# A two-layer decoder step: order of the first loads, of the last weight split and of the final store

## What was changed

SyncE issues weight chunk 0 first, then the residual in two halves with a semaphore each, then chunks 1 and 2; the page table is loaded behind the small weights. ScalarE splits chunk 0 ahead of the residual's blocks, and TensorE waits for each block's low part rather than for all eight. In each layer the high part of the next layer's chunk 2 moves ahead of the second normalization's scaling. VectorE makes `take_u(0)` and `take_u(1)` one behind the other, ahead of the wait for the small loads. The result is stored by pairs of blocks.

```diff
         def _(sp):
             for sig in chunk_in + [small_in]:
                 sig.begin(sp)
-            sp.dma_start(resv, xT).then_inc(x_in, 16)
-            sp.dma_start(table[:], page_table).then_inc(table_in, 16)
-
-            sp.wait_ge(table_in, 16)
...
                 for j in range(LEAD):
                     load_chunk(layer, j)
+                    if j == 0 and first:
+                        for half in range(2):
+                            blocks = slice(half * KD // 2, (half + 1) * KD // 2)
+                            sp.dma_start(resv[:, blocks], xT[:, blocks]).then_inc(x_in[half], 16)
                     if j == SLOTS - 1:
                         wait_alone(*x_ready(layer, 0))
                         small_in.up(sp.dma_start(sm[:], small[bass.ds(layer, 1)].rearrange("a p n -> p (a n)")))
                         if first:
+                            sp.dma_start(table[:], page_table).then_inc(table_in, 16)
                             load_past(layer)
+                            sp.wait_ge(table_in, 16)
...
-            sp.wait_ge(*x_ready(DEPTH - 1, 2 * KD))
-            sp.dma_start(yT, resv).then_inc(y_stored, 16)
-            sp.wait_ge(y_stored, 16)
+            for c in range(0, KD, 2):
+                sp.wait_ge(*x_ready(DEPTH - 1, KD + c + 2))
+                sp.dma_start(yT[:, c:c + 2], resv[:, c:c + 2]).then_inc(y_stored, 16)
+            sp.wait_ge(y_stored, 16 * KD // 2)
...
         def _(pe):
-            pe.wait_ge(first_lo, KD)
...
         def _(act):
-            act.wait_ge(x_in, 16)
-            for c in range(KD):
+
+            def first_high(c):
+                act.wait_ge(x_in[c // (KD // 2)], 16)
                 nc.scalar.activation(x_hi[:, c, 0:TOK], resv[:, c], ACT.Copy).then_inc(first_hi, 1)
...
-            for n in range(PAIRS):
+            high_part(0, 0)
+            for c in range(KD):
+                first_high(c)
+            for n in range(1, PAIRS):
                 high_part(0, n)
...
                         features_square(layer, 1, n - 2)
                         features_root(layer, 1)
+                        high_part(layer + 1, 2)
...
                         do(warm[:], eps[:, 0:1], ACT.Tanh, wait=False)
-                high_part(layer + 1, 2)
...
         def _(dve):
+            dve.sem_inc(x_lo_ready.sem, 2 * KD)
             for c in range(KD):
+                dve.wait_ge(x_in[c // (KD // 2)], 16)
                 dve.wait_ge(first_hi, c + 1)
-                v.tensor_tensor(x_lo[:, c, 0:TOK], resv[:, c], x_hi[:, c, 0:TOK].bitcast(F32), ALU.subtract).then_inc(first_lo, 1)
+                v.tensor_tensor(x_lo[:, c, 0:TOK], resv[:, c], x_hi[:, c, 0:TOK].bitcast(F32), ALU.subtract).then_inc(x_lo_ready.sem, 1)
...
                 dve.wait_ge(*past_in(layer, 1))
-                dve.wait_ge(*small_in(layer, 3))
                 dve.wait_ge(*conv_stored(layer, 0))
...
                 take_u(0)
+                take_u(1)
+                dve.wait_ge(*small_in(layer, 3))
...
-                take_u(1)
                 convolve(8)
```

More of the change, by code:

```diff
@@ L401, in decoder_kernel @@
         half_centered = Signal("half_centered", 2)
-        x_in = ctx.enter_context(nc.semaphore("x_in"))
+        x_in = [ctx.enter_context(nc.semaphore(f"x_in{half}")) for half in range(2)]
         first_hi = ctx.enter_context(nc.semaphore("first_hi"))
-        first_lo = ctx.enter_context(nc.semaphore("first_lo"))
         const_in = ctx.enter_context(nc.semaphore("const_in"))
@@ L1422, in _ @@
             for sig in owned:
-                sig.begin(dve)
+                if sig is not x_lo_ready:
+                    sig.begin(dve)
+            dve.sem_inc(x_lo_ready.sem, 2 * KD)
             for c in range(KD):
+                dve.wait_ge(x_in[c // (KD // 2)], 16)
                 dve.wait_ge(first_hi, c + 1)
-                v.tensor_tensor(x_lo[:, c, 0:TOK], resv[:, c], x_hi[:, c, 0:TOK].bitcast(F32), ALU.subtract).then_inc(first_lo, 1)
+                v.tensor_tensor(x_lo[:, c, 0:TOK], resv[:, c], x_hi[:, c, 0:TOK].bitcast(F32), ALU.subtract).then_inc(x_lo_ready.sem, 1)
             dve.wait_ge(zeroed, 1)
```

## The computation

```python
def decoder_layer(x, start, past, mix, ffn):
    ln1_g, ln1_b, w_gate, w_up, w_down, ln2_g, ln2_b = ffn
    y, state = token_mixer(x, start, past, *mix)    # x @ w_in; conv branch, attention branch; @ w_o
    x = layer_norm(ALPHA * x + y, ln1_g, ln1_b)
    h = jax.nn.silu(x @ w_gate) * (x @ w_up)
    x = layer_norm(ALPHA * x + h @ w_down, ln2_g, ln2_b)
    return x, state
...
    u = ua * jax.nn.sigmoid(ug)                     # the gating, first columns of x @ w_in
    u_ext = jnp.concatenate([prev, u], axis=1)      # then a causal depthwise convolution of width 31
```

## The kernel as it stood

| | before |
|---|---|
| median of 3 runs | 1074.01 us |
| the profiled execution's own time | 1072.84 us |
| its span | 1071.0 us |
| TensorE busy (PE) | 1002.6 us, 94% |
| GpSimd busy (POOL) | 752.7 us, 70% |
| VectorE busy (DVE) | 605.3 us, 57% |
| ScalarE busy (ACT) | 523.8 us, 49% |
| mean granted clock of TensorE | 0.989 |
| DMA, mean over the span | 173 GB/s |

### Profiler output for the unedited kernel

The page is one execution under the profiler, slowest core; times in us unless marked ns, Lnnn a source line. Parts: engine busy times, 40 slices in busy tenths (PEclk is TensorE's granted clock), DMA queues, the critical chain, the costliest instruction groups (busy, mean ns, idle before and its releaser), DMA issues.

```text
span 1071.0 us, 23759 instructions
## 1 busy us (share of the span) xinstructions
PE 1002.6 (94%) x7646; PEld 948.5 (89%) x7646; DVE 605.3 (57%) x1386; ACT 523.8 (49%) x966; POOL 752.7 (70%) x1081
## 2 busy tenths in 40 slices
PE   4999989988999999999989999898989999999995
PEld 4998878787989999999989977887889999999995
DVE  2769674556677555512446885645575765554124
ACT  3352654444565655533444345553455566555335
POOL 5778753443878888898657784543349788889984
PEclk9999999999999999999999999999989999999998
DMA  8875677322346764555267457663115345545542
GB/s 305 269 246 190 191 263 251 144 80 79 106 156 199 239 209 160 165 177 170 81 224 223 156 178 234 209 222 142 60 60 171 125 158 166 169 159 162 175 151 88
DMA packets 78343, 185.12 MB, mean 173 GB/s; under 512 B 9474, under 2 KB 42626, under 8 KB 77698
## 3 DMA queue, kind: packets, MB, share of 16 engines
q1 hardware_dynamic: 69714, 167.03, 48.0%
q10 hardware_dynamic: 8352, 15.59, 4.3%
q0 software_dynamic: 144, 0.89, 0.2%
HBM read 170.90 MB, written 12.57 MB: 171 GB/s over the span
## 4 chain that ended last, share of the span: by engine, by line
POOL 67%; issue 31%; POOLq 1%; DMA 1%; ACT 0%; SPq 0%
POOL w_lo L614 61%; POOL hid L637 3%; POOL res L635 2%; POOL res L644 1%; DMA table<-page_table_in 0%; POOLq L608 0%; DMA wch<-weights_in 0%; POOLq L632 0%; POOLq L154 0%; ACT w_hi L1064 0%; POOL hid L638 0%; POOL hid L635 0%; SPq L473 0%; POOLq L620 0%; POOLq L624 0%
## 5 line engine op out<-in xcount | busy, mean ns | idle before, releaser
L614 POOL TENSOR_TENSOR w_lo<-wch,w_hi 128x256 fp32r<-128x256 f32 x940 | 685.2, 767 | 306.9 <-ACT w_hi L1064 304.0
L686 PE MATMUL proj<-x_hi,w_hi 128*128 128x290 f32 (+1 forms) x1248 | 380.5, 305 | 23.7 <-POOL w_lo L614 18.3
L687 PE MATMUL proj<-x_hi,w_lo 128*128 128x290 f32 (+1 forms) x1248 | 371.7, 298 | 0.0
L688 PE MATMUL proj<-x_lo,w_hi 128*128 128x290 f32 (+1 forms) x1248 | 370.8, 297 | 0.0
L1064 ACT ACTIVATE w_hi<-wch 128x1024 fp32r<-128x1024 f32 x235 | 247.5, 1054 | 142.1 <-PE proj L709 75.9
L686 PEld LDWEIGHTS proj<-x_hi,w_hi 128*128 128x128 f32 x1248 | 236.9, 190 | 29.8 <-issue 18.6
L687 PEld LDWEIGHTS proj<-x_hi,w_lo 128*128 128x128 f32 x1248 | 237.6, 190 | 0.6
L688 PEld LDWEIGHTS proj<-x_lo,w_hi 128*128 128x128 f32 x1248 | 237.5, 190 | 0.0
L707 PE MATMUL proj<-hid_hi,w_hi 128*128 128x288 f32 x352 | 104.2, 296 | 0.0
L709 PE MATMUL proj<-hid_lo,w_hi 128*128 128x288 f32 x352 | 103.6, 294 | 0.0
L708 PE MATMUL proj<-hid_hi,w_lo 128*128 128x288 f32 x352 | 103.3, 294 | 0.0
(11 more groups left out here) (287 smaller groups left out, 1566.9 us busy)
## 6 DMA issues: line engine op xcount, KB each, us to landing
wch<-weights_in SPq DMA_DIRECT2D x235, 512.0 KB, 3.8
pg<-slc_pages_in SPq DMA_DIRECT2D x128, 128.0 KB, 2.4
pg<-cmp_pages_in SPq DMA_DIRECT2D x96, 128.0 KB, 3.1
wn<-win_in SPq DMA_DIRECT2D x16, 512.0 KB, 5.6
win_out<-wn ACTq DMA_DIRECT2D x4, 2048.0 KB, 8.5
pg<-cmp_pages_in ACTq DMA_DIRECT2D x32, 128.0 KB, 3.9
hid<-w_in SPq DMA_DIRECT2D x2, 1024.0 KB, 5.7
kv_out<-kv ACTq DMA_DIRECT2D x2, 864.0 KB, 3.9
```

What stands on the lines that cost most here:

```text
L614: last = nc.gpsimd.tensor_tensor(lo[:, cols], raw[:, cols], hi[:, cols].bitcast(F32), ALU.subtract)
L686: mm(ps, hi[:, kb], x[0][:, kb, 0:n], start=kb == 0, stop=False)
L687: mm(ps, lo[:, kb], x[0][:, kb, 0:n], start=False, stop=False)
L688: last = mm(ps, hi[:, kb], x[1][:, kb, 0:n], start=False, stop=kb == KD - 1)
```

## On the chip

About level: a run takes 0.34% less time than it did.

The changed kernel takes 1069.5 us against 1073.35 us, a ratio of 0.9966 with a 95% interval of 0.9957 to 0.9976: 3.6 us faster (0.0034 x 1073.35), where 11 were forecast. The profiled execution took 1068.51 us, with a span of 1066.7 us against 1071.0. Ratios are taken over executions in the faster of two states; one of the six of the kernel with the table first (1397.13 us, granted clock 0.655) and one of the kernel before beside the last two runs (1357.79 us, 0.688) were in the slower one and count in the medians alone.

What follows compares the result with a forecast made beforehand. TensorE, busy for 94% of the span, was taken to set the pace. Gains of 5 us at the start, 3 at the boundary and 3 at the end sum to 11 of 1074.0: 1063 us, range 1059 to 1068.

Steps and rivals of the forecast that it cites:

- its three gains: Time given back at the kernel's start, the layer boundary and behind the last product: 5 + 3 + 3 = 11 us.
- the pace setter: Whole kernel: TensorE, busy for 94% of the span; what it waits for is what the change can give back.
- Start, forecast 5 us: First loads: chunk 0 issued at about 1 us, its low part ready at about 9.5; 5 us of gain.
- the residual's waits by block: Start: blocks come in 2.77 us for all eight, a first-projection block takes 1.2 us, so these waits hardly show.
- 4 to 6: Start: range in us of the gain, by how much the DMA queue delays chunks 3 and 4 behind the later table.
- way to end slower: Page table behind 2.7 MB holds chunk 3; TensorE stalls repeatedly in first layer, clock falls: 1078 us; chance of slower 0.02.
- Boundary, forecast 3 us: Layer boundary: TensorE's waits for the decoding rows' gating and for a low part vanish, giving 3 us.
- Both should go: Layer boundary: the 2.7 us wait for gating and the 0.7 us wait for a low part disappear: 3 us.
- End, forecast 3 us: Behind the last product: earlier split and low part leave only a last pair's store, ending at about 1067.5, 3 us earlier.

Runs made afterwards that it cites:

- the last two runs: The changed kernel with page table issued first and w1, w2 behind chunk 5: 1062.98 us; and the changed kernel unaltered, for a second trace: 1066.66 us.

## Looking back

### Why the prediction was wrong: two of its three gains were mostly taken by the next load in the queue

**The main cause.** TensorE was let go earlier at the start and at the layer boundary, but the weight chunks that it needed a few outputs later came no earlier, or hardly so, and it stopped for them instead. With the page table issued ahead of the first chunk, and with the loads w1 (1 MB) and w2 (32 KB) moved from behind chunk 3 to behind chunk 5, nothing else altered, the changed kernel takes 1062.98 us, 10.9 below the kernel before (ratio 0.9898, 0.9871 to 0.9924). The forecast was 11 us, and the change as made gave 3.6.

**What bounds.** TensorE, busy for 94%, was named the pace setter. That held: whatever moved its last product moved the end, and the stretch behind that product is the rest.

**Start, forecast 5 us: failed.** The first product did come 5.3 us earlier, at 9.3 instead of 14.6, and the residual's waits by block didn't show, as forecast. The step that failed is the one that gave 1 us, "4 to 6", to the delay of chunks 3 and 4 behind the later page table. The table, 0.2 KB, was queued behind 2.9 MB and held SyncE for 8.0 us. Chunk 3 was issued at 15.5 us, a microsecond later than before the change, and chunk 4 could be split only at 25.48, where it had been 24.45. TensorE stood 2.8 us for it ahead of output 4, the fifth block of the layer's first projection. By output 5 the lead was down to 1.2 us in one execution; in another the clock fell to its lower level just there, and the lead was a lag of 1.6. With the old order of the first loads put back the changed kernel took 1069.52 us, as long as with the new one (ratios 0.996 and 0.9966): the term was worth about nothing, give or take 2 us, not 5. With the page table issued first, nothing else altered, it took 1066.73, and the stall was gone. The prediction had seen this delay, even as its way to end slower, but had not followed chunk 4 to the output that needs it.

A second, smaller part was left out of the 5 us: TensorE starts at half rate. In the changed kernel its products came 0.24 us apart from 9.3 to 14.9 us, as they did later in the stretch granted 0.50, and 0.13 apart from then on; in the kernel before they came 0.24 apart for 3.0 us only, from 14.6 to 17.6. So the lead of 5.3 us was 4.1 at output 1 (16.94 against 21.05), before any load was late, and 4.0 with both loads moved.

**Boundary, forecast 3 us: failed.** "Both should go" was right of the two waits, for the gating (2.7 us) and for a low part (0.7), but not of the time. The gating had waited for the loads w1 and w2. Chunk 4 stands behind them in the same queue, so it was the next thing missing: TensorE now waited 0.5 and 1.9 us for low parts ahead of outputs 3 and 4, and the stretch from the layer's first product to output 6 shrank only from 26.7 to 25.6 us. With w1 and w2 moved behind chunk 5 output 4 began 18.1 us behind the layer's first product instead of 19.1, and the kernel took 1064.76; with the table first as well, 16.9 us, and 1062.98. That w1's place holds chunk 4 back is shown well by the second of these and weakly by the first: from chunk 4's issue to its split it took 6.8 us in the changed kernel, 6.5 with w1 moved, 5.0 with both loads moved. Why the first gained so little there stays open. How the whole splits between the start and the boundary can't be told more finely than some 2 us, as the clock's falls differ from execution to execution.

**End, forecast 3 us: right, with a cost that was missed.** The stores by pairs and the moved split alone, put into the kernel before, took 1070.05 us, 3.2 below it. In the changed kernel the last stretch was 3.1 us shorter. The missed cost: GpSimd's low part now runs beside the normalization. Two of VectorE's products there take 1.17 and 1.19 us instead of 0.81 and 0.76, and GpSimd's four subtractions 4.04 instead of 2.77. At the layer boundary this made the next layer's activations 0.75 us later, and with them SyncE's first loads of that layer, chunk 3 among them. The Trainium skill, "SBUF — State Buffer", section "Who interferes with whom", names this pair: VectorE's tensor_tensor with both inputs in SBUF contends with GpSimd's reads. The trace agrees that they contend: each is some 44% to 57% longer where they overlap.

**The way to end slower (1078 us): not taken.** Its mechanism was at work, a late table and TensorE stalled at once, but it cost one stall of 2.8 us, not several, and a fall of the clock for 6.8 us in one of two executions.

The sum by what was found is 0 to 1 us at the start, about 1 at the boundary, 3 at the end, against 3.6 measured (2.6 to 4.6 by the interval). That the kernel with both loads moved comes so near to 11 us is partly luck: in its trace the start gave 4.0 and not 5, the boundary 3.4 and not 3.

### What to carry to other kernels

When an engine is let go earlier, follow the next two or three things that it will need, by their issue and landing times: a gain holds only if they come earlier too. A tiny load that a queue will wait on belongs ahead of the large ones, since here its place in the queue, not its size, set its landing. A wait removed in front of one consumer of a slow load is worth little while another load that is needed next stands behind the same one.

### What the runs showed of the hardware that was not expected

The 0.2 KB table, issued behind 1.2 MB of the residual, landed 4.7 us after its issue; behind 2.9 MB it held the queue 8.0 us, from about 4.9 to 12.9; issued first, it held nothing. The Trainium skill, "DMA: Bandwidth & Descriptors", section "Queues, rings and completion order", says that each DMA engine takes the descriptors of one ring in their order; by that rule a small load waits for the large ones ahead of it, and the trace agrees.

The granted clock fell to its lower level, 1.2 GHz, in a stall of TensorE of 2.8 us in one execution and not in one of 2.6 us at the same place in another; the difference at output 5 was 2.8 us (35.4 against 32.6). A single trace is no safe price for such a stall.
